# First weights in turn with shift and scale granules; the scale sums of the first stage as one-column products

## What was changed

The stream now begins with `ada(0, kp)`, `ada(1, kp)`, `dense kp` for kp from 0 to 3, and x is loaded ahead of it. Job 1 of the first stage is laid out untransposed, 256 output columns of all 1024 features in a granule, and PE sums it: `scale_columns` runs 16 fp32 products, each with 128x128 weights straight from the ring and one column of `c_act`, into two columns of a bank. For quarter 0 that is ahead of the transposes, for quarter m+1 inside dense granule m, behind its products with h_high. DVE stores shift and scale pair by pair (`store_pair`) and ACT and DVE make h pair by pair. The granule's slot is free once PE has used it. x is scaled on DVE, and the five products of `keep_going` go. Later stages are the same; `columns_stored` counts two jobs fewer.

```diff
@@ stream_plan
-    plan += ada((0, 1))
-
-    dense(24 + 8, ada(range(2, 8)), (4, 6, 8, 10, 12, 13, 14, 15, 16, 17, 18, 19, 20, 21, 22, 23) + 4 * (26,) + (27, 28, 29, 30))
+    for kp in range(4):
+        plan += [("ada", 0, kp), ("ada", 1, kp), ("dense", m)]
+        m += 1
+
+    dense(20 + 8, ada(range(2, 8)), (0, 2, 4, 6, 8, 9, 10, 11, 12, 13, 14, 15, 16, 17, 18, 19) + 4 * (22,) + (23, 24, 25, 26))
@@ semaphore counts of ada_dve
+        def taken(job, kp):
+
+            return (4 * (job - 1) if job else 0) + kp + 1
@@ SP, free_slot
+                elif kind[1] == 1:
+                    sp.wait_ge(ada_pe, kind[2] + 1)
                 else:
-                    sp.wait_ge(ada_dve, 4 * kind[1] + kind[2] + 1)
+                    sp.wait_ge(ada_dve, taken(kind[1], kind[2]))
@@ SP
             sp.dma_start(c_row[0:1, :], c_in).then_inc(c_row_s, 16)
-            load(0)
-            load(1)
             sp.dma_start(x[:, :, :], x_in.rearrange("(t p) n -> p t n", p=P)).then_inc(x_in_s, 16)
-            for n in range(2, N_OF[M_MOE[0]] + RING):
+            for n in range(N_OF[M_MOE[0]] + RING):
                 load(n)
 
-                if n == 4:
+                if n == 0:
                     sp.dma_start(const[:, 0:P], const_in[:, 0:P]).then_inc(const_s, 16)
-                elif n == 9:
+                elif n == 11:
                     sp.dma_start(const[:, P:], const_in[:, P:]).then_inc(tables_s, 16)
                     sp.dma_start(area[:, 4096:5120], decay_in).then_inc(decay_s, 16)
-                elif n == 10:
+                elif n == 14:
                     load_row(0, (0, G1))
@@ PE
+            def scale_columns(kp, bank):
+
+                n = ADA_OF[1, kp]
+                wait_landed(pe, n)
+                weights = ring[:, n % RING].rearrange("p a n -> p (a n)").rearrange("p (k n) -> p k n", k=KC)
+                for half in range(2):
+                    for k in range(KC):
+                        last = pe.matmul(ps[:, bank, half:half + 1], weights[:, k, half * P:(half + 1) * P], c_act[:, k:k + 1],
+                                         start=(k == 0), stop=(k == KC - 1), skip_group_check=True)
+                last.then_inc(ada_pe, 1)
+
@@ PE, dense_cols_first, between the products with h_high and those with h_low
+                if m < 3:
+                    pe.wait_ge(h_high_s, 2)
+                    pe.wait_ge(h_dve, 2)
+                    scale_columns(m + 1, 4)
                 pe.wait_ge(h_low_s, m + 1)
@@ PE, start
             last.then_inc(c_row_spread, 1)
+            pe.wait_ge(c_ready, 1)
+            scale_columns(0, 2)
             pe.wait_ge(const_s, 16)
             turn_xn(0)
-            pe.wait_ge(ada_dve, 7)
-            keep_going(0, 5, c_row)
@@ ACT, start
             act.activation(c_act[:, :], small_of("c"), ACT.Silu).then_inc(c_ready, 1)
+            act.wait_ge(x_in_s, 16)
+            for t in range(TT):
+                act.activation(xn[:, t, :], x[:, t, :], ACT.Square, accum_out=ssq[:, t:t + 1]).then_inc(squares_done, 1)
             act.wait_ge(c_row_spread, 1)
             act.activation(c_row[:, :].rearrange("p (b n) -> p b n", b=2), ps[:, 0:2, :], ACT.Silu).then_inc(c_row_ready, 1)
...
-            square_and_root(0)
             for t in range(TT):
-                act.wait_ge(rstd_ready, t + 1)
-                act.activation(xn[:, t, :], x[:, t, :], ACT.Copy, scale=rstd[:, t:t + 1]).then_inc(xn_ready, 1)
+                act.wait_ge(squares_done, t + 1)
+                act.activation(std[:, t:t + 1], ssq[:, t:t + 1], ACT.Sqrt, scale=1.0 / D, bias=eps[:, :]).then_inc(std_ready, 1)
             step(0)
-            h_of(0, h_ret, True, {1: 1, 3: 2})
+            for pair in range(4):
+                act.wait_ge(pair_stored, pair + 1)
+                act.wait_ge(xn_turned, pair + 1)
+                for k in (2 * pair, 2 * pair + 1):
+                    act.activation(h_high[:, k, :], ps[:, 4 + k // 2, (k % 2) * SEQ:(k % 2 + 1) * SEQ], ACT.Identity,
+                                   scale=mod[:, 0, 1, k:k + 1], bias=mod[:, 0, 0, k:k + 1]).then_inc(h_high_s, 1)
+                if pair:
+                    step(pair)
+                else:
+                    act.wait_ge(lg_ready, 1)
+                    act.activation(lg[:, 1, :], lg[:, 0, :], ACT.Exp, scale=-1.0).then_inc(act_chain, 1)
+                    act.wait_ge(lg_ready, 2)
+                    act.activation(lg[:, 3, :], lg[:, 2, :], ACT.Ln).then_inc(act_chain, 1)
...
-                    if m:
+                    if m >= 2:
                         step(m + LEAD)
@@ DVE
+            def store_pair(kp):
+
+                two = slice(2 * kp, 2 * kp + 2)
+                dve.wait_ge(ada_dve, kp + 1)
+                link(dve.tensor_tensor(mod[:, 0, 0, two], mod_sums[:, two], b_ada[:, 0, SH1, two], ALU.add))
+                dve.wait_ge(ada_pe, kp + 1)
+                link(dve.scalar_tensor_tensor(mod[:, 0, 1, two], ps[:, 4 if kp else 2, 0:2], 1.0, b_ada[:, 0, SC1, two],
+                                              ALU.add, ALU.add))
+                dve.tensor_tensor(mod[:, 0, 1, two], mod[:, 0, 1, two], norm_g[:, 0, 0, two], ALU.mult).then_inc(pair_stored, 1)
+
+            def h_pair(pair):
+
+                dve.wait_ge(h_high_s, 2 * pair + 2)
+                for k in (2 * pair, 2 * pair + 1):
+                    dve.tensor_scalar(h_ret[:, k, :], ps[:, 4 + k // 2, (k % 2) * SEQ:(k % 2 + 1) * SEQ],
+                                      mod[:, 0, 1, k:k + 1], mod[:, 0, 0, k:k + 1], ALU.mult, ALU.add).then_inc(h_dve, 1)
+                two = slice(2 * pair, 2 * pair + 2)
+                dve.wait_ge(h_dve, 2 * pair + 2)
+                dve.tensor_tensor(h_low[:, two, :], h_ret[:, two, :], h_high[:, two, :].bitcast(F32), ALU.subtract)\
+                   .then_inc(h_low_s, 1)
+
+            dve.wait_ge(c_row_ready, 1)
+            add_ada(0, 0)
+            scale_x(0)
+            store_pair(0)
+            step(0)
+            h_pair(0)
             dve.wait_ge(act_chain, 1)
             dve.tensor_scalar(lg[:, 2, :], lg[:, 1, :], 1.0, None, ALU.add).then_inc(lg_ready, 1)
-            dve.wait_ge(c_row_ready, 1)
-            add_ada(0, 0)
             add_ada(0, 1)
+            store_pair(1)
+            step(1)
+            h_pair(1)
             dve.wait_ge(act_chain, 2)
...
-            add_ada(0, 2)
-            for t in range(TT):
-                dve.wait_ge(std_ready, t + 1)
-                dve.reciprocal(rstd[:, t:t + 1], std[:, t:t + 1]).then_inc(rstd_ready, 1)
-            add_ada(0, 3)
-            for kp in range(4):
-                add_ada(1, kp)
-            step(0)
-            h_of(0, h_ret, True, {0: 1, 2: 2})
+            for kp in (2, 3):
+                add_ada(0, kp)
+                store_pair(kp)
+                step(kp)
+                h_pair(kp)
@@ host
         w = inp["w_ada"][layer][:, which * D:(which + 1) * D]
+        if (layer, which) == (0, SC1):
+            ada.append(w.reshape(KC, 128, 4, 256).transpose(2, 1, 0, 3).reshape(4, 128, GRAN))
+            continue
```

More of the change, by code:

```diff
@@ L240, in trunk_kernel @@
         ada_dve, ada_pool, ada_scaled = sem("ada_dve"), sem("ada_pool"), sem("ada_scaled")
+        ada_pe, pair_stored = sem("ada_pe"), sem("pair_stored")
         set_up, c_ready = sem("set_up"), sem("c_ready")
@@ L243, in trunk_kernel @@
         gate_summed, gate_stored, columns_stored = sem("gate_summed"), sem("gate_stored"), sem("columns_stored")
-        squares_done, std_ready, rstd_ready, xn_ready = sem("squares_done"), sem("std_ready"), sem("rstd_ready"), sem("xn_ready")
+        squares_done, std_ready, xn_ready = sem("squares_done"), sem("std_ready"), sem("xn_ready")
         xn_turned, h_act, h_dve, h_high_s, h_low_s = sem("xn_turned"), sem("h_act"), sem("h_dve"), sem("h_high_s"), sem("h_low_s")
@@ L383, in sum_gate @@
             def sum_gate(job, bank):
-                pe.wait_ge(ada_dve, 4 * job + 4)
+                pe.wait_ge(ada_dve, taken(job, 3))
                 pe.wait_ge(ada_pool, turns(job, 3))
@@ L908, in h_of @@
                 layer, which = stage // 2, 2 * (stage % 2)
-                act.wait_ge(columns_stored, 2 * stage + 2)
+                act.wait_ge(columns_stored, 2 * stage)
                 to, done, bank = (h_high, h_high_s, 4) if to_split else (tmp, h_act, 0)
@@ L936, in _ @@
             act.wait_ge(c_ready, 1)
-            act.wait_ge(lg_ready, 1)
-            act.activation(lg[:, 1, :], lg[:, 0, :], ACT.Exp, scale=-1.0).then_inc(act_chain, 1)
-            act.wait_ge(lg_ready, 2)
-            act.activation(lg[:, 3, :], lg[:, 2, :], ACT.Ln).then_inc(act_chain, 1)
-            act.wait_ge(x_in_s, 16)
             act.wait_ge(set_up, 1)
-            square_and_root(0)
             for t in range(TT):
-                act.wait_ge(rstd_ready, t + 1)
-                act.activation(xn[:, t, :], x[:, t, :], ACT.Copy, scale=rstd[:, t:t + 1]).then_inc(xn_ready, 1)
+                act.wait_ge(squares_done, t + 1)
```

(20 more changed lines are left out.)

## What the kernel has to compute

```python
c_act = jax.nn.silu(c)
for i in range(DEPTH):
    mod = c_act @ w_ada[i] + b_ada[i]
    sh1, sc1, g1, sh2, sc2, g2 = [m[:, None, :] for m in jnp.split(mod, 6, axis=-1)]
    h = _rmsnorm(x, norm_g[i, 0]) * (1 + sc1) + sh1
    y = retention or gMLP mixer of h          # starts with h @ w_in
    x = x + g1 * y
    h = _rmsnorm(x, norm_g[i, 1]) * (1 + sc2) + sh2
    x = x + g2 * _grouped_moe(h, ...)
```

## The kernel as it stood

| | |
|---|---|
| time, median of 3 runs | 1073.83 us (1072.92 to 1075.68) |
| the profiled execution, its own time | 1072.72 us |
| its span in the trace | 1070.7 us |
| PE busy | 1033.4 us, 97% of the span |
| DVE busy | 902.1 us, 84% |
| ACT busy | 656.7 us, 61% |
| transfers | 335.01 MB, mean 313 GB/s |

### Profiler output for the unedited kernel

One profiled execution on the slowest core, in us unless ns is written; L12 is line 12 of the kernel. 1 busy time (PEld: TensorE's weight loads), 2 busy tenths in 40 slices (PEclk: granted clock), 3 DMA queues, 4 the chain that ended last, 5 costly groups with the idle time before them and its releaser, 6 DMA issues.

```text
span 1070.7 us, 13295 instructions
## 1 busy us (share of the span) xinstructions
PE 1033.4 (97%) x5148; PEld 861.0 (80%) x5148; DVE 902.1 (84%) x888; ACT 656.7 (61%) x548; POOL 126.6 (12%) x92
## 2 busy tenths in 40 slices
PE   2999999999999999999999999999999999999997
PEld 1998886787888888888868898998788888888885
DVE  6988769878989989898876688677789998999986
ACT  4833355435777777777755443345567776777774
POOL 0174012000000000001002344412000000000100
PEclk9999999999999999999999999999999999999999
DMA  9967888671999989999946764747449999899992
GB/s 370 419 267 310 318 336 348 268 293 40 361 385 376 388 314 398 374 365 398 404 190 286 321 256 184 290 168 303 171 172 376 357 401 372 325 393 364 391 380 84
DMA packets 48290, 335.01 MB, mean 313 GB/s; under 512 B 5467, under 2 KB 5723, under 8 KB 8802
## 3 DMA queue, kind: packets, MB, share of 16 engines
q1 hardware_dynamic: 46786, 329.38, 78.4%
q0 software_dynamic: 576, 1.60, 0.8%
q10 hardware_dynamic: 864, 3.15, 0.7%
HBM read 330.41 MB, written 4.19 MB: 313 GB/s over the span
## 4 chain that ended last, share of the span: by engine, by line
PE 86%; DVE 7%; DMA 3%; ACT 2%; issue 2%; POOL 0%; SPq 0%; DVEq 0%; POOLq 0%
PE ps L694 32%; PE ps L414 19%; PE ps L719 16%; PE ps L499 9%; DMA ring<-stream_dram 3%; DVE ring L1253 2%; PE ps L608 2%; DVE w_low L302 2%; PE ps L473 1%; PE ps L704 1%; PE ps L861 1%; PE ps L480 1%; ACT w_high L294 1%; PE ps L552 1%; PE ps L664 0%
## 5 line engine op out<-in xcount | busy, mean ns | idle before, releaser
L302 DVE TENSOR_TENSOR w_low<-ring,w_high 128x2048 fp32r<-128x2048 f32 x260 | 605.3, 2337 | 95.5 <-ACT w_high L294 93.1
L294 ACT CAST w_high<-ring 128x2048 fp32r<-128x2048 f32 x260 | 496.1, 1913 | 205.7 <-DMA ring<-stream_dram 49.7
L694 PE MATMUL ps<-w_high,h_high 128*128 128x512 f32 x504 | 158.3, 395 | 0.0
L694 PE MATMUL ps<-w_high,h_low 128*128 128x512 f32 x504 | 156.0, 391 | 0.0
L694 PE MATMUL ps<-w_low,h_high 128*128 128x512 f32 x504 | 135.1, 390 | 0.0
L694 PEld LDWEIGHTS ps<-w_low,h_high 128*128 128x128 f32 x504 | 94.6, 188 | 20.4
L694 PEld LDWEIGHTS ps<-w_high,h_low 128*128 128x128 f32 x504 | 94.6, 188 | 20.1
L694 PEld LDWEIGHTS ps<-w_high,h_high 128*128 128x128 f32 x504 | 92.0, 188 | 17.4
L719 PE MATMUL ps<-w_high,piece_high 128*128 128x512 f32 x256 | 80.2, 392 | 0.0
L719 PE MATMUL ps<-w_high,piece_low 128*128 128x512 f32 x256 | 79.6, 390 | 0.0
L1171 POOL TENSOR_TENSOR ada_acc<-ada_acc,ring 128x1024 f32<-128x1024 f32 x16 | 52.2, 3260 | 228.5 <-DVE ada_acc L1242 160.2
(11 more groups left out here) (221 smaller groups left out, 1340.1 us busy)
## 6 DMA issues: line engine op xcount, KB each, us to landing
ring<-stream_dram SPq DMA_DIRECT2D x308, 1024.0 KB, 7.3
y_kept_dram<-scratch ACTq DMA_DIRECT2D x6, 512.0 KB, 8.1
rows<-gate_bias_dram SPq DMA_DIRECT2D x4, 512.0 KB, 9.4
x<-x_dram SPq DMA_DIRECT2D x1, 1024.0 KB, 9.8
out_dram<-xn SPq DMA_DIRECT2D x4, 256.0 KB, 2.4
area<-decay_dist_dram SPq DMA_DIRECT2D x1, 512.0 KB, 13.0
rows<-final_g_dram SPq DMA_DIRECT2D x1, 512.0 KB, 4.1
const<-const_dram SPq DMA_DIRECT2D x1, 384.0 KB, 12.2
```

Of the source, the lines that this page charges most:

```text
L294: act.copy(w_high[:, m % SPLIT], ring[:, n % RING]).then_inc(high_ready, 1)
L302: dve.tensor_tensor(w_low[:, m % SPLIT], ring[:, n % RING], w_high[:, m % SPLIT].bitcast(F32), ALU.subtract).then_inc(low_ready, 1)
L694: last = pe.matmul(ps[:, 2 * (e % 2) + h, :], a[:, k, (g % 2) * P:(g % 2 + 1) * P], w[:, m % SPLIT, kc, h * 512:(h + 1) * 512], start=(k = ...
```

## A guess before measuring

PE, busy for 97% of the span, was taken to bound the kernel. Start -8.8, blocks +11.3, chain +7.2 and clock +4.1 gave +13.8 on 1073.83, about 1087.5 us; range 1078 to 1099.

## Timing with the edit

Run time went up by 1.1%.

The changed kernel takes 1084.84 us in the median of four runs (1083.56 to 1089.56), the kernel before 1074.01 (1072.92 to 1075.68): a ratio of 1.0107 [1.0074, 1.0141], **slower by 10.8 us** by the medians; 13.8 had been forecast. The profiled execution took 1084.33 us, with a span of 1082.5 against 1070.7: 11.8 us to be found.

A forecast was written before the change was run, and what follows sets the result against it.

The forecast's parts named there:

- Dense 0 at 23.5: Start: PE's first dense product comes at 23.5 instead of 32.34, 8.8 us earlier, behind first block and transposes.
- A block of 3.76: Scale block on PE: 16 one-column fp32 products take 3.76 us at full clock; three later blocks add 11.3 us.
- The chain, 3.77, and 0.55 for split_low: From block end to PE's next dense products 3.77 us, split_low 0.55 late; three times, 7.2 us of PE waiting.
- The waits of 1.9 for w_high: Sign: PE waits about 1.9 us for ACT's w_high before granules 1, 2 and 3.
- A turn of 11.9: Dense granules at the start: from block to block 11.9 us, the sum of chain, products, split_low and block.
- The clock, 4.1: PE's lower clock at the start: 1.7 us for dense 0 and 0.8 for each later block, together 4.1.
- Granule 4 near 69: Sign: the first product of dense granule 4 starts near 69 instead of 55.6.
- Costed at nothing: Moved work of DVE, ACT, POOL and SP given no price, such as decay exponentials wanted only at dense granule 11.
- the same spacing as before: Sign: past the first product of granule 4, PE's work keeps its earlier spacing.
- The cover of DVE's decay steps: DVE's nine decay steps, 1.9 us, before pair 2: covered with 0.1 to spare, up to 1 us if not.
- The rival of a slower clock through the whole phase: PE stays at the lower level until granule 4, which starts at 90: +34.5, 1108; chance 0.08.
- those of a cheaper product: Scale blocks far below 3.76: at 0.5, 1067 (chance 0.04); or one pass per product, 1.9, 1074 (chance 0.05).

The follow-up runs named there:

- e2: Changed kernel with every second feature chunk left out of the scale sums, 8 products a block instead of 16; 1079.25 us, 1.0056 of the kernel before.
- e1: Changed kernel with ACT and DVE splitting the next dense granule before they wait for the scale pair; 1083.37 us, 1.0106 of the kernel before.
- e3: Changed kernel with ACT making the decay tables behind pair 2, while it waits for the third block; 1082.83 us, 1.0097 of the kernel before.
- e10: e9 with decay tables early again, two heads ahead of pair 3 and two behind it; 1068.90 us, 0.9965 of the kernel before.
- e6: Kernel before with its own stream order, PE summing the scale job in four blocks behind the transposes; 1091.15 us, 1.0163 of the kernel before.
- e4: Changed kernel with 14 fp32 products on ones ahead of the first block; 1082.91 us, 1.0095 of the kernel before.
- e9: e8 with DVE's store ahead of the split, and decay tables late, behind POOL's first rotary steps; 1075.16 us, 1.0011 of the kernel before.
- e8: Changed kernel plus edits of e1, e3 and e4, with PE and DVE each summing half of every scale granule; 1076.24 us, 1.0022 of the kernel before.
- e0: Changed kernel run once more with no edit; 1085.28 us, 1.0104 of the kernel before.

## Looking back

### Why the prediction was nearly right, step by step

- **Dense 0 at 23.5**: 22.95. x landed 7.5, ada(1,0) 12.69 (forecast 7.3 and 12.4), the first block took 6.82 against 7.4.
- **A block of 3.76**: 3.49 and 3.49 where the clock was full. The price taken from the four-column rows, 0.118 for a load with its matmul, measured 0.109, and e2 shows that it goes by the count of the products. The Trainium skill, TensorE: Matmul & The Clock Gate, section Back-to-back issue gap, gives the 60 cycles for a matmul taken by itself, and says that in a stream of weight loads and matmuls both set the distance. The trace agrees with the second: the prediction's estimate of 0.8 us for a block took the first. The Trainium skill's section LDWEIGHTS (loading the stationary operand) on the same page goes by the columns of the weights, an estimated 0.107 us for 128, and there the trace agrees at full clock; at the lower clock the rows say 0.213.
- **The chain, 3.77, and 0.55 for split_low**: 3.49, 3.56 and 3.50, then 0.41 in the first turn. The waits of 1.9 for w_high that were to show it did not appear (0.26 once), as slow h_low products filled them; e1 and the wait of 1.34 in e2 show that the chain stood behind them. A turn of 11.9 came out at 11.87 twice, in part by luck: block and chain were each cheaper, and 0.6 of lower clock in each turn, which the 11.9 did not hold, made up for it.
- **The clock, 4.1**: the term that was mis-sized. Dense 0 lost 0.9 (4.74 against 3.84); the second block 0.55 (4.04 against 3.49); dense 2's products with h_high 0.58 (2.91 against 2.33): 2.0 in all, worked out from these durations, as no run holds the clock up beside full blocks. The clock fell in all three turns, as expected, but most of it lay under the chain's wait. The prediction had halved the price of the later blocks for that, to 2.4 for three, and it was 1.1; e1 shows the other side, where the wait went and the clock took its place.
- **Granule 4 near 69**: 65.0. Of the 4.2 us between the 13.8 and the 9.6, the clock is 2.1, the start 0.6, the blocks 0.8, and the chain with its split_low the rest.
- **Costed at nothing**: this step failed. ACT's decay tables were said to be wanted only by the scores at dense granule 11. Their own results are, but the tables stand between ACT's splits and their products ahead of POOL's sums, and what stands behind them feeds the first gate sum: 3.9 us later, 2.9 of it PE's waiting there, shown by e3, which moves the tables and loses the wait. So "the same spacing as before" behind granule 4 did not hold either. The prediction looked at who reads the moved result and not at who stands behind the moved instruction in its queue. The cover of DVE's decay steps held in the changed kernel (DVE waited 0.49 for the second block) and failed in e2.

The sum was 13.8 and the medians say 10.8. That they are so near is in part luck: 4.2 us too many up to granule 4 and 3.9 uncounted behind it have opposite signs and nearly cancel. The 1.7 returned at the end was in no sum, and the medians lie 1.0 closer together than the two profiled executions. The rival of a slower clock through the whole phase did not come, and those of a cheaper product fell with the 3.49.

### What to carry to other kernels

A one-column fp32 product with full weights cost nearly what a four-column one did (0.109 us a record against 0.118): taking a sum from DVE to PE so pays only as far as PE would have stood anyway. Here all of the sum cost time, and half of it, with the rest left to DVE, was part of the version that gained (e10). When work is moved in time, follow each of its queues to the instructions behind it, not only its result to its readers. A lower clock and a wait that follow from the same products are to be added only as far as they do not cover each other.

### What was not expected of the hardware

In these runs one-column fp32 products did not raise the clock, and blocks of 32 records did not keep it: 27.3 us of them without a gap stayed at 0.213 us a record (e6's profiled execution), and a block that began at full clock fell to 0.50 within it (e4). With blocks of 16 records it stayed up from 9 to 1060 us in e10, but fell at 14.1 us, at the end of the first such block, in e9. POOL's products beside DVE's sums took those from 1.22 to 2.30 us (e3, e8), and it holds the other way too: POOL's addition of 1024 columns took 2.40 us at 71.58, beside a DVE step that reads one operand from PSUM, and 4.25 at 103.93 and 4.33 at 82.88, beside splits that read both from the same memory as POOL. Short falls of the clock late in the span, none to four in an execution, each worth an estimated 1.3 us (e0's rest is 4.0 longer with three of them), come at different places in executions of one kernel (e0 against the first); what sets them off there was not tried.
